# RWKV inverse: the diagonal blocks' rows spread by picking products, the scatter in one instruction per lane, and the state update placed between the lanes' spreads

### What is the reference?

```
def step(S, inp):
    rt, wt, kt, vt, kkt, at = inp
    sa = jnp.einsum('rbhvk,rbhk->rbhv', S, -kkt)
    S = S * wt[..., None, :] + sa[..., None] * (kkt * at)[..., None, :] + vt[..., None] * kt[..., None, :]
    return S, jnp.einsum('rbhvk,rbhk->rbhv', S, rt)
```

### What was edited?

- The expansion (L2146) and `C.rows` go. `C.D` feeds PE directly.
- `spread_pe` multiplies `C.D` of a lane (48 columns) by 7 picking matrices (128x128 each), one for each row of a block but the last. Seven products of 128x48 take the place of one of 128x384. The results lie in PSUM by row, and the solve reads them there with another stride.
- The picking matrices are built once by GpSimd from the identity, at the start of the block.
- When tile r is far and n has two lanes (n = 2, 3, 5), lane 1's spread is issued behind `state_pe(r, 0)`, which before came after both.
- When tile r is near (n = 1), VectorE solves first and does `state_dve(r, 0)` then.
- The scatter is one instruction per lane over 128 partitions, into `C.ZM`. PE then makes both the transposes and, by products with the identity, the plain copies into the other half of the array: 24 products per lane where there were 12. `first_act` copies both PSUM banks (768 columns, before 384).

```
-    def spread_pe(pe, n):
-
-        before(pe, "grown", n)
-        for d in range(lanes(n)):
-            done(pe, "expanded", n, d + 1)
-            nc.tensor.matmul(S.PS[3 + 2 * d][:, 0:2 * HW], C.same_block, C.rows[:, d, :, :, :].rearrange("p b s u -> p (b s u)"),
-                             start=True, stop=True).then_inc(f["spread"].sem, 1)
+    def spread_pe(pe, n, which):
+
+        if 0 in which:
+            before(pe, "grown", n)
+        if n == 0:
+            pe.wait_ge(picks_set, 1)
+        for d in which:
+            done(pe, "diagonal", n, d + 1)
+            right = C.D[:, d, :, :].rearrange("p b u -> p (b u)")
+            for t in range(BLOCK - 1):
+                row = BLOCK - 1 - t if d else t
+                mm = nc.tensor.matmul(S.PS[3 + 2 * d][:, t * DIAG_W:(t + 1) * DIAG_W], C.pick[:, row, :], right, start=True, stop=True)
+            mm.then_inc(f["spread"].sem, 1)
...
-            spread_pe(pe, n)
+            behind = [1] if r is not None and not is_near(r) and lanes(n) == 2 else []
+            spread_pe(pe, n, [d for d in range(lanes(n)) if d not in behind])
         if r is not None:
             state_pe(pe, r, 0)
+        if n is not None:
+            spread_pe(pe, n, behind)
...
-            run = [turned_by(C.TW[rows_of(1 - h), d, 1, p, c, :], rows_of(1 - h), S.PS[2 + 2 * d][rows_of(h), side(c, p)])
-                   for c in range(2) for p in range(NP) for h in range(2)]
+            run = []
+            for c in range(2):
+                for p in range(NP):
+                    for h in range(2):
+                        x = rows_of(h)
+                        run.append(turned_by(C.ZM[x, d, p, c, :], x, S.PS[2 + 2 * d][x, side(c, p)]))
+                        run.append(one(S.PS[3 + 2 * d][rows_of(1 - h), side(c, p)], ident[x, x], C.ZM[x, d, p, c, :]))
...
-        nc.scalar.copy(C.TW[:, d, 0, :, :, :].rearrange("p q c n -> p (q c n)"), bank(2 + 2 * d)).then_inc(f["first"].sem, 1)
+        nc.scalar.copy(C.TW[:, d, :, :, :, :].rearrange("p a c q n -> p a (c q n)"),
+                       S.PSALL[:, 2 + 2 * d:4 + 2 * d, 0:2 * HW]).then_inc(f["first"].sem, 1)
...
-        link(dve, nc.vector.tensor_reduce(out, kept.rearrange("p b (q u) -> p b u q", u=BLOCK), AX.X, ALU.add))
-        shape = [P, 2 * NP, BLOCK, BLOCK]
-        nc.vector.tensor_tensor(C.rows[:, d, :, :, :], C.D[:, d, :, :].unsqueeze(2).to_broadcast(shape),
-                                C.place[:, d, :].unsqueeze(1).unsqueeze(3).to_broadcast(shape), ALU.mult).then_inc(f["expanded"].sem, 1)
+        nc.vector.tensor_reduce(out, kept.rearrange("p b (q u) -> p b u q", u=BLOCK), AX.X, ALU.add).then_inc(f["diagonal"].sem, 1)
...
-        if r is not None:
+        solve_first = r is not None and n is not None and is_near(r)
+        if r is not None and not solve_first:
             state_dve(dve, r, 0)
         if n is not None:
             solve_dve(dve, n)
+            if solve_first:
+                state_dve(dve, r, 0)
...
+            nc.gpsimd.tensor_copy(C.pick.rearrange("p s (q v) -> p s q v", v=BLOCK),
+                                  ident.rearrange("p (q s) -> p s q", s=BLOCK).unsqueeze(3).to_broadcast([P, BLOCK, P // BLOCK, BLOCK]),
+                                  ).then_inc(picks_set, 1)
```

More of the change, by code:

```diff
@@ L100 @@
     "state_b": (P, 2, NP, W2), "state_b_next": (P, OTHERS, NP, W2), "state_c": (P, 2, NP, N), "state_c_next": (P, OTHERS, NP, N),
-    "c_mask": (P, 2, LEVELS + 3, N), "c_ident": (P, N), "c_block": (P, N + 2 * BLOCK + P),
+    "c_mask": (P, 2, LEVELS + 3, N), "c_ident": (P, N), "c_block": (P, N + 2 * BLOCK),
 }
@@ L1548, in __init__ @@
         self.AKRK = [area.cut(2, 2, NP, 2, N) for area in (X, near)]
+        self.pick = near.cut(BLOCK, P)
         self.ARR = [X.cut(2, 2, NP, P) for _ in range(2)]
@@ L1559, in __init__ @@
         self.mask, self.id64 = X.cut(2, LEVELS + 3, N), X.cut(N)
-        self.block = X.cut(N + 2 * BLOCK + P)
+        self.block = X.cut(N + 2 * BLOCK)
         self.in_block, self.place = fold(self.block[:, 0:N], N // BLOCK, BLOCK), fold(self.block[:, N:N + 2 * BLOCK], 2, BLOCK)
-        self.same_block = self.block[:, N + 2 * BLOCK:]
         self.D, self.X, self.part = (rs.cut(2, 2 * NP, BLOCK) for _ in range(3))
-        self.rows = Z.cut(2, 2 * NP, BLOCK, BLOCK)
         self.reset = rs.cut(2 * NP * CPAD)
@@ L1577, in recur_c @@
     scaled_by = dict(decay_arg=1, tanh=1, sw=1, summed=1, ep=1, exped=1, ends=1, a_em=1, b_rows=1, a_rows=1, ka=1, k_dir=1,
-                     k_rows=1, gram_l=1, masked_l=1, unit_l=1, expanded=1, spread=1, scattered=1, t_turned=1, first=1, lt=LEVELS,
+                     k_rows=1, gram_l=1, masked_l=1, unit_l=1, diagonal=1, spread=1, scattered=1, t_turned=1, first=1, lt=LEVELS,
                      zm=LEVELS, tz=LEVELS, grown=LEVELS, turned=3, copied=3, v_moved=1)
@@ L1597, in recur_c @@
     n_bonus, n_tiles, n_solved = [0], [0], [0]
+    DIAG_W = 2 * NP * BLOCK
     ident = S.const("ident")
@@ L2153, in solve_dve @@
         done(dve, "x_set", n, 1)
-        rows = S.PSALL[:, 3:2 + 2 * m:2, 0:2 * HW].rearrange("p d (b s u) -> p d b s u", s=BLOCK, u=BLOCK)
+        rows = S.PSALL[:, 3:2 + 2 * m:2, 0:(BLOCK - 1) * DIAG_W].rearrange("p d (s b u) -> p d s b u", s=BLOCK - 1, u=BLOCK)
         for t in range(BLOCK - 1):
@@ L2158, in solve_dve @@
             here = C.X[:, 0:m, :, t:t + 1].to_broadcast([P, m, 2 * NP, BLOCK - 1 - t])
-            link(dve, nc.vector.tensor_tensor(part, rows[:, :, :, t, later], here, ALU.mult))
+            link(dve, nc.vector.tensor_tensor(part, rows[:, :, t, :, later], here, ALU.mult))
             link(dve, nc.vector.tensor_tensor(x, x, part, ALU.add))
     def scatter_dve(dve, n, d):
[L2164 to L2170, removed]
-        ins.then_inc(f["scattered"].sem, 1)
+        shape = [P, 2 * NP, N // BLOCK, BLOCK]
+        inv = C.X[:, d, :, ::-1] if d else C.X[:, d, :, :]
+        nc.vector.tensor_tensor(C.ZM[:, d, :, :, :].rearrange("p c k (q u) -> p (c k) q u", u=BLOCK), inv.unsqueeze(2).to_broadcast(shape),
+                                C.in_block.unsqueeze(1).to_broadcast(shape), ALU.mult).then_inc(f["scattered"].sem, 1)
     def beside_dve(dve, n, items):
@@ L2726 @@
     shared["c_block"] = arr(_np.concatenate([row % N // BLOCK == _np.arange(N) // BLOCK, row % BLOCK == _np.arange(BLOCK),
-                                             BLOCK - 1 - row % BLOCK == _np.arange(BLOCK), row // BLOCK == _np.arange(P) // BLOCK],
+                                             BLOCK - 1 - row % BLOCK == _np.arange(BLOCK)],
                                             1).astype(f32))
```

2 lines of the change are left out of this document (1 added, 1 removed).

### Where does the old version spend its time?

One profiled execution on the slowest core, in us unless ns is written; L12 is line 12 of the kernel. 1 busy time (PEld: TensorE's weight loads), 2 busy tenths in 40 slices (PEclk: granted clock), 3 DMA queues, 4 the chain that ended last, 5 costly groups with the idle time before them and its releaser, 6 DMA issues. The chain is left out here.

```text
span 833.6 us, 19223 instructions; the slowest of 8 cores (815.3 to 833.6 us)
## 1 busy us (share of the span) xinstructions
PE 704.4 (85%) x8553; PEld 630.0 (76%) x8553; DVE 403.4 (48%) x844; ACT 262.8 (32%) x550; POOL 104.7 (13%) x99
## 2 busy tenths in 40 slices
PE   1788999999999968998368787777768798999996
PEld 0268999999999944565257686766658688999996
DVE  2178600799544347445575677665584533111001
ACT  2176423622413043631225254534333211110000
POOL 0100104222422003100040204011060000000000
PEclk9679999999999988868559897988869989999999
DMA  8964011211210137554100000000000299875800
GB/s 267 331 203 152 1 37 65 76 51 51 76 51 26 26 114 244 212 207 166 61 10 3 2 14 2 4 3 3 2 2 4 84 328 381 285 267 200 298 6 29
DMA packets 18290, 90.59 MB, mean 109 GB/s; under 512 B 1824, under 2 KB 4128, under 8 KB 13856
## 3 DMA queue, kind: packets, MB, share of 16 engines
q1 hardware_dynamic: 18144, 89.36, 31.5%
q0 software_dynamic: 64, 0.00, 0.0%
HBM read 88.17 MB, written 1.19 MB: 107 GB/s over the span
## 5 line engine op out<-in xcount | busy, mean ns | idle before, releaser
L1658 PE MATMUL banks<-early 64*64 64x64 f32 (+2 forms) x1824 | 75.2, 237 | 20.4 <-DVE early L2079 6.3
L1658 PEld LDWEIGHTS banks<-early 64*64 64x64 f32 (+2 forms) x1824 | 66.1, 149 | 30.9 <-issue 9.5
L465 PE MATMUL banks<-h_high_r,w_high_r 128*128 128x390 f32 (+1 forms) x400 | 77.4, 333 | 2.9 <-ACT h_high_r L537 2.6
L465 PE MATMUL banks<-h_high_r,w_low_r 128*128 128x390 f32 (+1 forms) x400 | 74.3, 328 | 0.0
L465 PE MATMUL banks<-h_low_r,w_high_r 128*128 128x390 f32 (+1 forms) x400 | 73.9, 327 | 0.0
L401 POOL TENSOR_TENSOR w_low_r<-early,w_high_r 128x1024 fp32r<-128x1024 f32 x19 | 46.0, 2427 | 213.0 <-ACT w_high_r L521 213.0
L465 PEld LDWEIGHTS banks<-h_high_r,w_high_r 128*128 128x128 f32 x400 | 68.0, 192 | 5.3 <-issue 2.9
L465 PEld LDWEIGHTS banks<-h_high_r,w_low_r 128*128 128x128 f32 x400 | 67.5, 192 | 0.0
L465 PEld LDWEIGHTS banks<-h_low_r,w_high_r 128*128 128x128 f32 x400 | 67.0, 192 | 0.3 <-DVE h_low_r L724 0.3
L2481 PE MATMUL banks<-early 128*128 128x144 f32 x448 | 59.9, 298 | 3.2 <-DVE early L2643 2.9
L2481 PEld LDWEIGHTS banks<-early 128*128 128x128 f32 x448 | 58.6, 199 | 4.2 <-issue 3.1
(11 more groups left out here) (318 smaller groups left out, 1227.0 us busy)
## 6 DMA issues: line engine op xcount, KB each, us to landing
early<-in_w SPq DMA_DIRECT2D x23, 1024.0 KB, 6.3
early<-in_w_mod SPq DMA_DIRECT2D x10, 1536.0 KB, 7.9
early<-in_w_in SPq DMA_DIRECT2D x29, 512.0 KB, 3.9
mlstm_columns<-in_w SPq DMA_DIRECT2D x9, 1024.0 KB, 6.4
early<-in_x SPq DMA_DIRECT2D x3, 1560.0 KB, 39.6
rwkv_columns<-in_w_mod_first SPq DMA_DIRECT2D x2, 2048.0 KB, 19.7
early<-in_w_mod_first SPq DMA_DIRECT2D x2, 2048.0 KB, 31.4
early<-in_w_out SPq DMA_DIRECT2D x4, 1024.0 KB, 13.0
```

Of the source, the lines that this page charges most:

```text
L465: mm = nc.tensor.matmul(bank[:, 0:width], w[:, slot, k, :], x[:, g, k, 0:width], start=(q == 0 and k == 0), stop=(q == 2 and k == KB - 1))
L1658: return (lambda: nc.tensor.matmul(out, left, right, start=start, stop=stop)), flag
```

### How fast was the old version?

| what | value |
| --- | --- |
| median of 3 runs | 833.08 us (830.54 to 834.5) |
| the profiled execution's own time | 835.4 us |
| its span on the slowest core (core 3) | 833.6 us |
| spans of the 8 cores | 815.3 to 833.6 us |
| PE busy over the span | 704.4 us (85%) |
| VectorE, ScalarE, GpSimd busy | 403.4, 262.8, 104.7 us |

### Did it help?

Run time stayed within half a per cent, down by 0.44%.

The kernel after took 829.21 us in the median (19 runs), the kernel before 832.47 us (19 runs). The ratio is 0.9956, with a 95% interval from 0.9937 to 0.9975. A second measurement gave 828.27 against 833.25 us, ratio 0.9953 (0.9936 to 0.9970). The medians here are over all runs, while the ratios and their intervals leave out the runs in which the cores of one die show a lower clock and the time is some per cent longer, so a ratio can differ a little from the quotient of its medians. So the kernel is 3.3 to 5 us faster, just inside the 0.5% that was called no change, and the intervals reach beyond it; the forecast was 831.6 us in a range from 824 to 837. The profiled execution had a time of its own of 830.2 us.

The account below looks back on a forecast made before the run. The scan's own chain, shut between barriers, was taken to bound the kernel. Tile terms -0.7, -0.7, +0.7, +0.7, -2.3 and +0.8 sum to -1.5 us, taking 833.1 to 831.6 us; range 824 to 837.

Parts of the forecast that it names:

- The pitch of a 48-column product: In the spreads on PE: each weight load and matmul pair takes 0.11 us at full clock, 0.21 at the lower.
- The solve right behind its spread: Tiles 2, 3 and 5: VectorE's solve starts right at its spread's end, removing a 1.63 us lag seen in tile 3.
- The waits ahead of the spreads: PE's waits for VectorE before the scan's spreads fall from 20.4 us to some 10 to 13 us.
- the faster rival: In the scan: filled PE gaps keep the granted clock up; -9.3 us, 823.8 at full effect; chance 0.29.
- with the low clock where it was: Premise of the tile-by-tile sum over the scan's preparations: low-clock stretches stay in place; the sum is -1.5 us.
- twice the products at the transposes: PE's transposes in every tile: 24 more products per lane at 0.033 us, +0.8 us per lane at full clock.
- Tile 0: Preparation n = 0: spreads end about 0.8 us later at low clock, transposes add; +0.8 us, between 0 and +4.
- Tile 4: Preparation n = 4, one lane: later spread end, transposes and copy outweigh the scatter's saving; +0.7 us.
- Tile 5: Preparation n = 5: earlier solve and scatter let transposes start 2.2 us earlier, taking 3.2 instead of 2.7; -2.3 us.
- The clock stays up: In the scan: closing the gaps before lane 1's spreads removes low-clock stretches; -9.3 us at full effect; chance 0.29.
- The low clock lasts longer: Four scan tiles: weight-bound spreads lengthen each low stretch by 3.3 us; net +5.3 us, 838.4; chance 0.13.
- Hidden anyway: PE's later inputs come unchanged; n = 2 and 3 gain 0, n = 5 -1; about 834.5; 0.58 together with the forecast.

Follow-up runs that it names:

- the scatter alone: Kernel before with only one scatter instruction per lane, doubled transpose products and the wide first copy: 827.77 us, ratio 0.9986 to before.
- the picks alone: Kernel before with only the seven picking products per lane replacing expansion and wide product, in all tiles: 828.06 us, ratio 0.9969 to before.
- the order alone: Kernel before with only state products between spreads (n = 2, 3, 5) and solve ahead of state update (n = 1): 827.58 us, ratio 0.9955.

### Why was the prediction right, and where it was not?

The total fell into its range, with 829.2 against 831.6 us, and the likeliest class (within 0.5%) holds, barely. But the forecast's sum is made of terms that missed to both sides, and that they met so near to what was measured is luck.

**What held.** The pitch of a 48-column product: 112 and 213 ns, against 0.11 and 0.21. It was read from the two neighbouring forms, and the second spread's 3.22 us against 3.2 follows from it. The solve right behind its spread (lag 0.04 us). Two scatters in 1.03 us, first copies of 0.80. The waits ahead of the spreads fell further than forecast: 7.0 us, in 6 waits of up to 1.8, against "some 10 to 13"; the second lanes wait for nothing. The granted clock on the whole: the low time of the six preparations is 79.4 and 73.3 us against 79.1, so the faster rival, that closing the gaps keeps the clock up, was rightly not the forecast. Tile by tile it did not hold: "with the low clock where it was" is a premise of every term of the sum, and the low time fell in tiles 1 and 3 and rose in 0 and 4.

**The mis-sized term: "twice the products at the transposes", +0.8 us per lane.** It took 0.033 us each from a run of 48 and doubled it. The 96 instructions took the time of the 48, as "the scatter alone" shows. The rows of before held no run of transposes mixed with plain products, and the working took the pitch as a price per instruction, which the doubled run does not bear out. The sum took in 1.6 us of it in each of n=1, 2 and 3, 0.8 in n=4 and 0.5 in n=5, some 6 us in all. With the term at nothing the same sum comes to some -7.6 us and the forecast to 825.5 (an estimate), lower than what was measured. Of the scatter part's cost the wider first copy (+0.32) remains, and 0.2 us in tile 1. In tiles 2 and 3 the scatter alone gains 1.3 and 1.7, as its scatters come 1.2 us sooner; its +0.4 in tiles 1 and 4 is too small to be read.

**What ate that.** Tile 0, +2.5 instead of +0.8. The two spreads end 0.9 us later, as the working had it. What it missed is the clock behind them: PE's way from there to the transposes took 7.04 us instead of 5.8, since all of it fell on the lower clock on all 8 cores. With the picks 96 columns wide it took 5.6 and 6.1 us, and the tile 46.0 and 46.7 instead of 48.1 and 47.8. Tile 4, +1.3 instead of +0.7, though its transposes were free; there the picks alone show +1.7 and the order alone, which doesn't touch its spread, +2.1. Tile 4's time goes with its low time from core to core, so at least part of it is clock. Tile 5, -1.5 instead of -2.3, and tile 1, +0.4 instead of +0.7, where free transposes would have made -0.9. In tile 1 picks alone give -1.1, and with the scatter (+0.4 alone) +0.3 in one execution; why the two don't add I did not resolve.

**The rivals.** "The clock stays up" was named with the right prize: 823.8 at full effect. It failed in the kernel after, since filling the gaps with narrow picks left the low time on the whole as long as it was. The row that spoke against it, a PE busy throughout that lost its clock, was the right one to trust. But its time comes, and more than that, when the picks are made wider: 819.5 and 818.3 us, with 54.8 and 36.4 us of low time left. The prediction asked only whether the gaps go; the width of the products that fill them was the larger lever. The Trainium skill ("TensorE: Matmul & The Clock Gate", section "What's actually happening") says that the clock is throttled by default and that a busy PE is released from it. Here PE was busy 193.6 of 236 us where it had been busy 175.5, and the granted clock was 0.80 after 0.81; the gain that this rule by itself would have forecast didn't come.

"The low clock lasts longer" did not come on the whole (79.4 and 73.3 against 79.1), but it is what happened in tile 0 and 4: low time 26.5 and 14.7 us against 21.0 and 11.5. "Hidden anyway" put tiles 2 and 3 at 0; -1.3 and -3.2 were measured, so it does not hold as it stood, though a part of tile 3's gain came with less of the lower clock.

**What stays open.** The size of the clock's effect in a single tile can't be forecast from these runs: in one execution tile 4 went from 11.5 to 19.9 us of low time with an edit elsewhere. Why added columns raise the granted clock no run shows; they show that they do, on two chips, at two widths, and with and without the order and the scatter. Nor was it tried whether other narrow products of the scan (the 64x64 ones above all) could be widened in the same manner.

### What carries over to other kernels?

When a stretch of a kernel shows the lower clock, price an edit at both levels and don't add prices tile by tile: here the low time fell in some tiles and rose in others, and the gains of single tiles did not add up. If products keep their pitch when they get more columns, as here from 48 to 96, the added columns cost nothing, so try the same products wider before restructuring anything: widening one product gave 9 us, about twice what the whole change gave. And before doubling a count of small products, ask whether the new ones go to another part of the array; then they may cost nothing.

### What did the runs show of the hardware that was not expected?

With 128x128 fp32 weights, matmuls of 48 and of 96 columns stood 112 ns apart at the full clock and 213 ns at the lower one, and those of 144 columns some 122 and 240 ns. The low time of the six preparations was 79.4 and 73.3 us with 48 columns, 57.5 and 54.8 with 96, and 36.4 with 144, with the same weights, order and count of instructions; the sum of the preparations fell from 231.3 and 229.1 to 222.7 and 223.2 and to 218.6 us. Ninety-six matmuls of 64x64, transposes and plain ones in turn in different quadrants, took as long as 48 of transposes alone, 1.6 us at the full clock and 2.8 at the lower one. Within one execution, cores that ran the same code of tile 4 took from 32.3 us with 5 us of lower clock to 39.1 us with 29.
